# PV products behind the even head's p and scores, and the copy of y behind the exponential, in a hybrid SGU and sparse-attention block

## The edit

Four edits. On ScalarE the copies of y (`copy_yT`) stand behind the copy of p and the next exponential of their head, instead of ahead of them. On TensorE the PV product of the pair before stands behind the even head's p transposes and the scores, instead of ahead of them. `LATE_AT` puts VectorE's late selection steps of tiles 3 to 6 at even heads, but for one. The transposes of x's tile 1 stand ahead of the last two blocks of tile 0's first projection, instead of behind them.

```diff
@@ -1046,13 +1046,13 @@
                         hi_mix(t - 2)
                     if h == Q_AT and t + 1 < T:
                         hi_q(t + 1)
+                    hi_pT(t, h)
+                    if m + 1 < T * H:
+                        exps(*divmod(m + 1, H))
                     if h == 0 and t > 0:
                         copy_yT(t - 1, 1)
                     if h == 4:
                         copy_yT(t, 0)
-                    hi_pT(t, h)
-                    if m + 1 < T * H:
-                        exps(*divmod(m + 1, H))
                     if m in last_units:
                         tanh_z(last_units[m])
                     if m in FIRST_HALF_W_AT:
@@ -1179,6 +1179,8 @@
             def within(t):
 
                 def between(k):
+                    if k == 6 and t == 0:
+                        xT(1)
                     if k == 4 and t == 1:
                         xT(2)
                     if k == 4 and t >= 2:
@@ -1187,9 +1189,7 @@
 
             for t in range(T):
                 project(KVI, t, within(t))
-                if t == 0:
-                    xT(1)
-                elif t + 2 < T:
+                if 0 < t < T - 2:
                     xT(t + 2)
 
             def late_keys(k):
@@ -1363,11 +1363,11 @@
                         mT(t - 2, 0)
                         mT(t - 2, 1)
                         pending = out_steps(t - 2)
-                    if m % 2 == 0 and m > 0:
-                        pv(m // 2 - 1)
                     pT(t, h)
                     if m + 2 < T * H:
                         scores(*divmod(m + 2, H))
+                    if m % 2 == 0 and m > 0:
+                        pv(m // 2 - 1)
             for _ in range(steps_left):
                 next(pending)
             mT(T - 2, 0)
@@ -1742,7 +1742,7 @@
 
             late = late_steps()
 
-            LATE_AT = ((2, 4, 6, 7), (0, 1), (1, 2, 7), (1, 2, 5, 6), (1, 2, 5, 6), (0, 1, 2, 5, 6), (1, 2, 5), ())
+            LATE_AT = ((2, 4, 6, 7), (0, 1), (1, 2, 7), (1, 2, 4, 6), (0, 2, 4, 6), (0, 2, 4, 6), (0, 1, 2, 4), ())
 
 
             def twice_silu(t):
```

## The program it belongs to

```python
h = rmsnorm(x, norm_gain)                       # x (1, 1024, 1024)
a_u, a_v, a_z, b_q, b_k, b_v, b_z, i_q, i_k, i_w = split(h @ w_in)   # w_in (1024, 3272)
ya = gelu(a_u) * (masked(sgu_w) @ layernorm(gelu(a_v)) + sgu_b)      # 128-row blocks, 4 groups
q, k = rmsnorm(b_q per head), rmsnorm(b_k)      # 8 heads of 64, one k and one v for all
idx = sum_h relu(i_q[h] @ layernorm(i_k).T) * i_w[h]                 # chunk-causal (64)
sel = top_k(idx, 256)
p = softmax(q @ k[sel].T / 8 - slope[h] * |i - sel|)
yb = p @ v[sel]
mixed = concat(rmsnorm(ya) * silu(a_z), rmsnorm(yb) * silu(b_z))
out = x + mixed @ w_out                         # w_out (1024, 1024), all float32
```

## Baseline

| | |
|---|---|
| time, median of 3 runs | 554.12 us (554.07 to 554.3) |
| profiled execution | 554.17 us, span 552.4 us |
| PE busy | 541.1 us (98%) |
| PEld / DVE / ACT / POOL busy | 460.8 / 444.0 / 372.4 / 187.6 us |
| mean granted TensorE clock | 0.999 |
| chain that ended last | PE 82%, DVE 12%, ACT 3%, issue 1%, DMA 1% |
| PE idle ahead of the projections' first matmuls of a block, until the low part of x transposed (L1409) | 1.1 us in two waits, the longer 0.96 us |

### Its profile

One profiled execution on the slowest core, in us unless ns is written; L12 is line 12 of the kernel. 1 busy time (PEld: TensorE's weight loads), 2 busy tenths in 40 slices (PEclk: granted clock), 3 DMA queues, 4 the chain that ended last, 5 costly groups with the idle time before them and its releaser, 6 DMA issues.

```text
span 552.4 us, 8938 instructions
## 1 busy us (share of the span) xinstructions
PE 541.1 (98%) x2968; PEld 460.8 (83%) x2968; DVE 444.0 (80%) x1111; ACT 372.4 (67%) x713; POOL 187.6 (34%) x285
## 2 busy tenths in 40 slices
PE   7999999999999999999999999999999999999997
PEld 7998888888888888887888888878888888889886
DVE  5786878899989998999879888897787887876631
ACT  5985777759996677778988576875565656565510
POOL 1871000104469996676220003563003030020230
PEclk9999999999999999999999999999999999999999
DMA  8724110004321111221112144612211202020032
GB/s 251 234 73 134 26 32 21 0 16 126 103 81 51 47 39 39 68 67 41 57 59 76 56 127 119 196 42 75 58 57 30 86 20 78 1 76 21 2 115 76
DMA packets 39982, 39.69 MB, mean 72 GB/s; under 512 B 6144, under 2 KB 28160, under 8 KB 39936
## 3 DMA queue, kind: packets, MB, share of 16 engines
q1 hardware_dynamic: 38416, 39.11, 23.7%
q10 hardware_dynamic: 1520, 0.01, 0.2%
HBM read 30.72 MB, written 8.39 MB: 71 GB/s over the span
## 4 chain that ended last, share of the span: by engine, by line
PE 82%; DVE 12%; ACT 3%; issue 1%; DMA 1%; SPq 0%; ACTq 0%; DVEq 0%
PE ps_proj L1116 42%; PE ps_proj L1298 11%; PE ps_lg L1146 5%; PE ps_lg L1145 5%; PE ps_tp L1255 5%; PE ps_proj L1270 4%; PE ps_lg L1298 3%; DVE cand L1549 2%; PE ps_tp L1217 1%; DVE w_lo L1454 1%; PE ps_tp L1133 1%; DMA kvi_raw<-in_w_in_dram 1%; DVE xT_lo L1780 1%; PE ps_tp L1291 1%; DVE wT_sgu L1644 1%
## 5 line engine op out<-in xcount | busy, mean ns | idle before, releaser
L1116 PE MATMUL ps_proj<-w_hi,xT_hi 128*128 128x512 f32 (+1 forms) x432 | 164.7, 381 | 2.1 <-DVE xT_lo L1409 1.1
L1116 PE MATMUL ps_proj<-w_lo,xT_hi 128*128 128x512 f32 (+1 forms) x432 | 161.1, 373 | 0.0
L1116 PE MATMUL ps_proj<-w_hi,xT_lo 128*128 128x512 f32 (+1 forms) x432 | 161.0, 373 | 0.0
L951 ACT ACTIVATE ps_lg<-score,cand 128x768 f32<-128x768 f32 (+2 forms) x96 | 96.0, 1000 | 10.6 <-DVE cand L1549 10.4
L1116 PEld LDWEIGHTS ps_proj<-w_hi,xT_hi 128*128 128x128 f32 x432 | 81.4, 188 | 15.1 <-DVE xT_lo L1409 2.3
L1116 PEld LDWEIGHTS ps_proj<-w_lo,xT_hi 128*128 128x128 f32 x432 | 81.4, 188 | 14.9
L1116 PEld LDWEIGHTS ps_proj<-w_hi,xT_lo 128*128 128x128 f32 x432 | 81.6, 189 | 11.9
L1008 ACT CAST xT_hi<-ps_tp 128x128 fp32r<-128x128 f32 (+3 forms) x89 | 40.3, 488 | 57.9 <-PE ps_tp L1255 57.6
L1780 DVE TENSOR_TENSOR xT_lo<-ps_tp,xT_hi 128x128 fp32r<-128x128 f32 (+3 forms) x89 | 47.1, 559 | 27.4 <-ACT xT_hi L1008 27.2
L992 ACT ACTIVATE lo_f<-lo_f,negmax 128x128 f32<-128x128 f32 (+7 forms) x64 | 50.2, 785 | 0.2
L1454 DVE SCALAR_TENSOR_TENSOR w_lo<-stage,g_in,w_hi 128x512 fp32r<-128x512 f32 x48 | 43.4, 907 | 7.6 <-ACT w_hi L803 7.1
(11 more groups left out here) (195 smaller groups left out, 1142.7 us busy)
## 6 DMA issues: line engine op xcount, KB each, us to landing
stage<-in_w_in_dram SPq DMA_DIRECT2D x48, 256.0 KB, 2.7
x_in<-in_x_dram SPq DMA_DIRECT2D x8, 512.0 KB, 5.0
lo_f<-in_x_dram SPq DMA_DIRECT2D x7, 512.0 KB, 3.9
out_dram<-lo_f SPq DMA_DIRECT2D x7, 512.0 KB, 3.5
q_scratch<-nat SPq DMA_DIRECT2D x8, 256.0 KB, 2.0
q_in<-q_scratch SPq DMA_DIRECT2D x8, 256.0 KB, 3.8
stage<-in_w_out_dram SPq DMA_DIRECT2D x8, 256.0 KB, 2.6
z_scratch<-nat SPq DMA_DIRECT2D x8, 256.0 KB, 2.1
```

Of the source, the lines that this page charges most:

```text
L951: act.activation(ps_lg[i % 2][:, 0:keys(t)], score[:, sc_off[t]:sc_off[t] + keys(t)], ACT.Sign, bias=cand[:, t:t + 1].bitcast(F32), scale= ...
L1116: mm = pe.matmul(ps_proj[u % 2][:, 0:n], a[:, k, rows], b[:, k, 0:n], start=(k == 0 and i == 0), stop=(k == KB - 1 and i == 2))
```

## On the chip

Slower: a run takes 2.2% more time than it did.

The changed kernel takes 566.2 us (565.94 to 566.36) against 554.21 us of the kernel before in the same comparison: ratio 1.0217, 95% interval 1.0202 to 1.0232. It is 12 us slower. The forecast was slower by 5.4 us, with a range up to 563.5.

A forecast was written before the change was run, and what follows sets the result against it. The prediction took TensorE to bound the kernel where the change acts; its terms, +5 +3.6 +0.5 -3 -0.7, made about +5.4 us, so 559.5 us, range 554.3 to 563.5, with chance 0.79 of slower.

The forecast's parts named there:

- the waits for y: Heads 2 and 6, p's transposes waiting for VectorE's read of y: may add 0.5 us.
- the idle time won back: Attention stage: of at most some 4.3 us of TensorE bubbles, 3 us won by the new places of y's copy and PV.
- a cost that it put at nothing: TensorE's new waits in the attention stage: each paid in full, with no term for any cost beyond its length.
- TensorE bounds the attention stage and pays every new wait in full: From 300 us to the end TensorE is busy 244.88 of 252.40 us, so every new wait is paid in full.
- The mixed rows' wait at head 0: Head 0, tiles 4 to 7: p waits for VectorE's read of mixed rows; 1.4 us lost at tile 7, about 5 in all.
- The q wait at head 4: Head 4, tiles 4 to 6: p waits for VectorE's read of q; 1.2 us lost at tile 6, 3.6 us in all.
- The earlier transpose of x: At the start: it fills up to 0.7 of the 0.96 us wait.

## Looking back

### Why the direction was right and the size wrong

The main cause of the 12 us (554.21 to 566.2 us) is shown: from tile 4 on TensorE's transposes share two PSUM banks, the transposes of p, the attention weights, reuse the bank that the transposes of mixed rows, q or y have just filled, and with the PV matmuls (p times v) behind p TensorE stands still until VectorE has read that bank. The three kinds of wait rose from 0.6 to 12.6 us. With PV put back ahead of p in tiles 4 to 7 alone the kernel took 551.64 us, and TensorE's transposes of p (L1255) had 1.2 us of idle time ahead of them instead of 14.0. With PV left behind p and two more steps of the output product put in between at heads 4 and 6, the waits there went too, and the kernel took 559.44 us. No run gave the transposes a third bank from tile 4 on, so that way out is not shown. The Trainium skill, "Perfetto Trace Analysis", section Optimizing Tensor Performance, says that independent matmul groups should rotate through PSUM banks, so that the read of one overlaps the next group's matmuls; the traces agree: where PV stood between a bank's fill and its next use, the reads ran beside it but for 0.6 us; with PV behind p TensorE stood still for the rest of the read in 13 places, 0.3 to 1.5 us each.

The steps that failed are two terms of the forecast's sum, the waits for y and the idle time won back, and a cost that it put at nothing, what the waits cost beyond their own length. Point by point:

- That TensorE bounds the attention stage and pays every new wait in full held, and a little more than in full: taking away the mixed rows' and the q waits (8.9 us) alone gave 9.6 us back; covering the q waits and four of the five y waits (6.0 us) with other matmuls gave 6.8.
- The mixed rows' wait at head 0, forecast as about 5 us in tiles 4 to 7, measured 5.1: 0.8 in tile 4, 1.3 to 1.5 in each of the others. The 1.4 us that the forecast read at tile 7 would make 5.6 in four tiles, so that the sum came out so close is in part luck. The q wait at head 4, forecast as 3.6 us in tiles 4 to 6, measured 3.8. Both were sized by the moment at which VectorE's read had ended in the trace before, set against the moment at which p would then be due.
- The forecast put the waits for the read of y, at heads 2 and 6, at 0.5 us; this is the first term that was mis-sized. They measured 3.7 us, 3.1 more than before the change. Of the three losses it alone was not read from a row. The y read is short (0.69 us), but VectorE comes to it late, behind the bias of a later head (1.08 us at 896 keys) and, at the worst place, a selection step of 1.28 us; that one wait is 1.47 us. How much VectorE's order matters here was seen when its selection steps were put back where they were before the change, with PV still behind p: the y waits grew to 9.1 us and the kernel to 571.6 us.
- The forecast let the new places of PV and of the copy of y win back 3 of the 4.3 us that TensorE stood idle in the attention stage; this is the second term. It took that time for waits on the exponential and on the copy of p. Of some 3 us with a named releaser only 0.5 us was an exponential's; the others, but for 0.2 us of the output product, were waits for banks too. PV's new place does not shorten those that stand ahead of the mixed rows (0.8 us in both kernels), and those of p for the read of an earlier p (L1780) grew from 0.6 to 0.8. By the second group of the mixed rows' transposes at head 0 of tile 4 the changed kernel is ahead by 1.9 us (393.71 against 395.60), 0.8 of it already won at the first scores (310.15 against 310.99) and so 1.1 in tiles 0 to 3.
- The earlier transpose of x, forecast at up to 0.7 us, fits those 0.8 us: the longer wait of the first projections for the low part of x fell from 0.96 to 0.32 us, and the projection that started at 17.96 us then starts at 17.25. No run had this edit alone.

With the measured terms the sum is 5.1 + 3.8 + 3.1 - 1.1 - 0.8, or 10.1 us. The rest, some 2 us, is the cost that the forecast had put at nothing. From those transposes at head 0 of tile 4 to the end TensorE took 170.4 us instead of 156.8, 13.6 more, and the three kinds of wait make 12.0 of them. The transposes of p are busy 30.7 us in that stretch instead of 29.4, and that is 1.3 more; the last 0.3 us is about the balance of TensorE's other idle time, in which 0.6 us ahead of the transposes of y (L1281) is new. When PV went back in tiles 4 to 7, 14.6 us returned for 12.6 us of waits. Why the transposes of p are busy for longer is not shown.

The rivals: that the moved selection steps made VectorE late is refuted by the 571.6 us above. That the new place of the copies of y costs time by itself is refuted by the kernel with those copies, the new selection list and the earlier transpose of x, but PV ahead of p everywhere: 552.09 us, 1.9 us less than before the change. With PV behind p no run put the copies back, so what they do to the waits there is not shown. PV behind p in tiles 0 to 3, where three banks serve the transposes up to head 4 of tile 3, makes no loss (551.64 against 552.09 us).

### What to carry to other kernels

Before moving a block of matmuls on a saturated TensorE, look at what its duration hides: list the buffers that are filled just ahead of it and used again just behind it, and set the reader's end in the trace against the moment at which the next use would come. Other work can stand in its place; here two more steps of the output product (1.4 us) did at heads 4 and 6 what PV had done. And size each such wait from the reader's place in its own engine's queue, not from the length of the read: a 0.69 us read cost up to 1.5 us of TensorE.

### What the runs showed of the hardware

TensorE resumed quickly: at two of these places the next transpose started 0.06 us after VectorE's read ended (481.91 to 481.97, and 472.39 to 472.45). The waits cost more than their own length: the 271 recorded transposes of p into `ps_tp` show 41.8 us of busy time in the changed kernel, 40.7 us before the change, and 40.0 us with PV back ahead of p in tiles 4 to 7. The group rows of the page, first the changed kernel's:

```profile
L1255 PE MATMUL ps_tp<-ident,lo_f 128*128 128x128 f32 x271 | 41.8, 276 | 14.0 <-DVE xT_hi L1804 5.1
```

then that of the kernel before:

```profile
L1255 PE MATMUL ps_tp<-ident,lo_f 128*128 128x128 f32 x271 | 40.7, 276 | 2.4 <-DVE hi_f L1794 0.6
```

and then that of the kernel with PV back ahead of p in tiles 4 to 7:

```profile
L1255 PE MATMUL ps_tp<-ident,lo_f 128*128 128x128 f32 x271 | 40.0, 275 | 1.2 <-DVE xT_lo L1783 0.8
```

From the changed kernel to the last one idle and busy time together fall by 14.6 us, which is what the time fell by. That the 1.8 us of busy time in it are the starting and ending of runs of matmuls that a wait cut in two, is our reading (the seven transposes at head 4 of tile 6 took 0.93 us in one run before the change, 0.60 and 0.55 us in two after it); no run measured it by itself.
